# Hybrid encoder layer with product-key experts: picks read unscaled scores, slot 0 indexed first, the last two slots fetched by halves

## The diff under test

Three edits. First, the copy to SU is gone. DVE reads the scores where PE left them, in PSUM (banks 6 and 7), as soon as `sc_done` is counted. The factor `h_r` is positive and the same for all scores of a token, so it changes no order. It is applied later, as the scale of ACT's exponential and of the negated maximum. PE waits for `su_used` (DVE has read the scores of two heads before) where it waited for `sc_out`. Second, `first_picks` forms slot 0's row number from the two best keys right after MAX_INDEX, counts `idx_ready` for it, and only then forms the candidates and the numbers of slots 1 to 7. POOL waits for one count ahead of gather 0 and for a second ahead of gather 1. Third, the last two slots are fetched by four gathers of 0.52 MB in the order u126, u127, v126, v127, all of them issued behind the wait of slot 127.

```diff
+LATE = 2
...
-                act.activation(SU[h % 2][:, :, :], tiles(6 + h % 2)[:, 0:2, :], ACT.Copy, scale=h_r).then_inc(sc_out, 1)
...
-                act.activation(GEXP[:, hs], TOPC[:, hs], ACT.Exp, bias=g_nmax[:, h:h + 1], accum_out=g_sum[:, h:h + 1]
+                act.activation(GEXP[:, hs], TOPC[:, hs], ACT.Exp, bias=g_nmax[:, h:h + 1], scale=h_r, accum_out=g_sum[:, h:h + 1]
...
                 if h >= 2:
-                    pe.wait_ge(sc_out, h - 1)
+                    pe.wait_ge(su_used, h - 1)
...
-                if n == SLOTS - 1:
-                    pe.wait_ge(v_last_in, 16)
+                if n >= SLOTS - LATE:
+                    pe.wait_ge(v_last_in[n - (SLOTS - LATE)], 16)
...
-                dve.wait_ge(sc_out, 1)
+                dve.wait_ge(sc_done, 1)
                 n = FIRST_PICKS
                 for a in range(2):
-                    ins = dve.max(TOPV[:, a, 0:n], SU[0][:, a, :])
+                    ins = dve.max(TOPV[:, a, 0:n], tiles(6)[:, a, :])
                 link(ins)
-                dve.tensor_tensor(CAND[:, 0:n * n].rearrange("p (a b) -> p a b", a=n), spread(TOPV[:, 0, 0:n], 2, n),
-                                  spread(TOPV[:, 1, 0:n], 1, n), ALU.add)
                 for a in range(2):
-                    ins = dve.max_index(TOPI[:, a, 0:n], TOPV[:, a, 0:n], SU[0][:, a, :])
+                    ins = dve.max_index(TOPI[:, a, 0:n], TOPV[:, a, 0:n], tiles(6)[:, a, :])
                 link(ins)
+                dve.scalar_tensor_tensor(out=IDX[:, 0:1], in0=TOPI[:, 0, 0:1], scalar=float(KEYS), in1=TOPI[:, 1, 0:1],
+                                         op0=ALU.mult, op1=ALU.add).then_inc(idx_ready, 1)
                 dve.tensor_copy(KEYF[:, :, 0:n], TOPI[:, :, 0:n])
+                link(dve.tensor_tensor(CAND[:, 0:n * n].rearrange("p (a b) -> p a b", a=n), spread(TOPV[:, 0, 0:n], 2, n),
+                                       spread(TOPV[:, 1, 0:n], 1, n), ALU.add))
...
-                if n == 0:
-                    pool.wait_ge(idx_ready, 1)
+                if n < 2:
+                    pool.wait_ge(idx_ready, n + 1)
...
                 if n >= RING:
                     pool.wait_ge(fma, n - RING + 1)
-                if n < SLOTS - 1:
+                if n < SLOTS - LATE:
                     pool.indirect_dma_start(UV[n % RING][:, :], None, uv, bass.IndirectOffsetOnAxis(ap=IDX[:, n:n + 1], axis=0)
                                             ).then_inc(uv_in[n % RING], 16)
...
+            pool.wait_ge(last_ready, 1)
+            single = uv.rearrange("e (a d) -> (e a) d", a=2)
+            for i in range(2):
+                for j in range(LATE):
+                    ring = (SLOTS - LATE + j) % RING
+                    pool.indirect_dma_start(UV[ring][:, i * D:(i + 1) * D], None, single,
+                                            bass.IndirectOffsetOnAxis(ap=LAST[:, i, j:j + 1], axis=0)
+                                            ).then_inc(v_last_in[j] if i else uv_in[ring], 16)
```

More of the change, by code:

```diff
@@ L193, in build @@
         GEXP = at("GEXP", 164.5, [P, SLOTS])
-        SU = [at(f"SU{i}", 188 + i, [P, 2, KEYS]) for i in range(2)]
         SU2 = at("SU2", 190, [P, 2, KEYS])
@@ L201, in build @@
         ABF, KSUM = at("ABF", 198.75, [P, 2, TOPK]), at("KSUM", 199, [P, 2, TOPK])
-        LAST_F, LAST = at("LAST_F", 199.25, [P, 1]), at("LAST", 199.3125, [P, 2], U32)
+        LAST_F, LAST = at("LAST_F", 199.25, [P, LATE]), at("LAST", 199.3125, [P, 2, LATE], U32)
         UV = [at(f"UV{i}", kb, [P, 2 * D]) for i, kb in enumerate((16, 24, 48, 56, 80, 88, 112, 120))]
@@ L231, in build @@
             sem(n) for n in ("mt_tr", "mt_hi", "mt_lo", "wo_done", "h_ready", "h_root", "h_tr", "hw_out", "h_norm"))
-        q_done, q_out, sc_done, sc_out, su_used, idx_ready, top_ready, g_exp, g_ready = (
-            sem(n) for n in ("q_done", "q_out", "sc_done", "sc_out", "su_used", "idx_ready", "top_ready", "g_exp", "g_ready"))
+        q_done, q_out, sc_done, su_used, idx_ready, top_ready, g_exp, g_ready = (
+            sem(n) for n in ("q_done", "q_out", "sc_done", "su_used", "idx_ready", "top_ready", "g_exp", "g_ready"))
         dot, diag, fma, y_half, y_sq, y_bias_ready, y_root, y_norm = (
@@ L236, in build @@
         y_ready = [sem(f"y_ready{i}") for i in range(2)]
-        zeros_ready, warm, last_ready, v_last_in = (sem(n) for n in ("zeros_ready", "warm", "last_ready", "v_last_in"))
+        zeros_ready, warm, last_ready = (sem(n) for n in ("zeros_ready", "warm", "last_ready"))
+        v_last_in = [sem(f"v_last_in{i}") for i in range(LATE)]
         act_own, dve_own = sem("act_own"), sem("dve_own")
@@ L1054, in first_picks @@
                 keys_at(TOPP[:, 0:n], n, n, 3)
-                dve.scalar_tensor_tensor(out=IDX[:, 0:n], in0=KSUM[:, 0, 0:n], scalar=float(KEYS), in1=KSUM[:, 1, 0:n],
+                dve.scalar_tensor_tensor(out=IDX[:, 1:n], in0=KSUM[:, 0, 1:n], scalar=float(KEYS), in1=KSUM[:, 1, 1:n],
                                          op0=ALU.mult, op1=ALU.add).then_inc(idx_ready, 1)
@@ L1062, in picks @@
                 hs = slice(h * TOPK, (h + 1) * TOPK)
-                su = SU[h % 2]
-                dve.wait_ge(sc_out, h + 1)
-                ins = top16([su[:, a, :] for a in range(2)], [SU2[:, a, :] for a in range(2)],
+                dve.wait_ge(sc_done, h + 1)
+                ins = top16([tiles(6 + h % 2)[:, a, :] for a in range(2)], [SU2[:, a, :] for a in range(2)],
                             [TOPV[:, a, :] for a in range(2)], [TOPI[:, a, :] for a in range(2)])
@@ L1072, in picks @@
                 link(top16([CAND[:, :]], [CAND2[:, :]], [TOPC[:, hs]], [TOPP]))
-                dve.tensor_scalar(g_nmax[:, h:h + 1], TOPC[:, h * TOPK:h * TOPK + 1], -1.0, None, ALU.mult
+                dve.tensor_scalar(g_nmax[:, h:h + 1], TOPC[:, h * TOPK:h * TOPK + 1], h_r, -1.0, ALU.mult, ALU.mult
                                   ).then_inc(top_ready, 1)
@@ L1079, in picks @@
                 if h == PEER_HEADS - 1:
[L1081 to L1084, removed]
+                    link(dve.scalar_tensor_tensor(out=LAST_F[:, :], in0=KSUM[:, 0, TOPK - LATE:], scalar=float(KEYS),
+                                                  in1=KSUM[:, 1, TOPK - LATE:], op0=ALU.mult, op1=ALU.add))
+                    dve.tensor_scalar(LAST[:, 0, :], LAST_F[:, :], 2.0, None, ALU.mult)
+                    dve.tensor_scalar(LAST[:, 1, :], LAST_F[:, :], 2.0, 1.0, ALU.mult, ALU.add).then_inc(last_ready, 1)
                 dve.wait_ge(g_exp, h + 1)
@@ L1147, in _ @@
             for n in range(SLOTS):
-                if n == 0:
-                    pool.wait_ge(idx_ready, 1)
+                if n < 2:
+                    pool.wait_ge(idx_ready, n + 1)
                 elif n == TOPK // 2 or n % TOPK == 0:
-                    pool.wait_ge(idx_ready, n // TOPK + 2)
+                    pool.wait_ge(idx_ready, n // TOPK + 3)
                 if n >= RING:
                     pool.wait_ge(fma, n - RING + 1)
-                if n < SLOTS - 1:
+                if n < SLOTS - LATE:
                     pool.indirect_dma_start(UV[n % RING][:, :], None, uv, bass.IndirectOffsetOnAxis(ap=IDX[:, n:n + 1], axis=0)
                                             ).then_inc(uv_in[n % RING], 16)
[L1157 to L1163, removed]
+            pool.wait_ge(last_ready, 1)
[6 more added lines that the diff above has]
+                                            ).then_inc(v_last_in[j] if i else uv_in[ring], 16)
 def kernel(x, norm_mix_w, w_in, hgrn_lb_param, hgrn_norm_w, diff_lambda, diff_norm_w, w_out, norm_ffn_w,
```

## The program it belongs to

```
n1 = RMSNorm(x);  h = x + W_out [ HGRN2(n1) || DiffAttention(n1) ]
n2 = RMSNorm(h)                                  # scale h_r per token, then a weight
q  = n2 @ w_query                                # 8 heads x 256
s1 = q[:, :128] . sub_keys[h, 0];  s2 = q[:, 128:] . sub_keys[h, 1]      # 128 keys each
v1, i1 = top_k(s1, 16);  v2, i2 = top_k(s2, 16)
top, pos = top_k(v1[:, None] + v2[None, :], 16)  # of 256 candidates
idx = i1 * 128 + i2 at pos;   g = softmax(top)
out = sum over 8 heads x 16 picks of  g * gelu(u[idx] . n2) * v[idx]
y = RMSNorm(h + out)
```

## Where the time went without the edit

| what | us |
|---|---|
| runs, median (lowest to highest) | 705.05 (703.59 to 706.03) |
| the profiled execution, its own time | 703.37 |
| its span, first to last instruction of the slowest core (core 6) | 701.4 |
| spans of the 8 cores | 687.7 to 701.4 |
| issue of the first gather on core 6 | 286.58 |
| last matmul of slot 127 ends | 696.26 |

### One profiled run, no edit

The page is one execution under the profiler, slowest core; times in us unless marked ns, Lnnn a source line. Parts: engine busy times, 40 slices in busy tenths (PEclk is TensorE's granted clock), DMA queues, the critical chain, the costliest instruction groups (busy, mean ns, idle before and its releaser), DMA issues.

```text
span 701.4 us, 6340 instructions; the slowest of 8 cores (687.7 to 701.4 us)
## 1 busy us (share of the span) xinstructions
PE 557.6 (79%) x2060; PEld 349.8 (50%) x2060; DVE 378.9 (54%) x788; ACT 263.4 (38%) x618; POOL 193.8 (28%) x166
## 2 busy tenths in 40 slices
PE   7999999999989999758578488398497486576665
PEld 6887788988756897524134135144153132222211
DVE  3856944386545423873654754744843834734343
ACT  5836226400554551243333343333423423432324
POOL 4203003411320130423323242252153153243320
PEclk9899899899999998979979989989799799899999
DMA  8914403500350659599999999999999999999994
GB/s 224 299 41 127 113 0 84 157 1 0 81 160 7 234 148 339 163 321 334 337 339 341 332 335 340 329 346 334 324 338 339 339 334 342 333 334 333 337 342 175
DMA packets 32145, 170.70 MB, mean 243 GB/s; under 512 B 3952, under 2 KB 4464, under 8 KB 15088
## 3 DMA queue, kind: packets, MB, share of 16 engines
q0 software_dynamic: 18576, 134.23, 56.7%
q1 hardware_dynamic: 13536, 36.07, 17.3%
HBM read 169.76 MB, written 0.52 MB: 243 GB/s over the span
## 4 chain that ended last, share of the span: by engine, by line
PE 44%; DMA 37%; DVE 12%; issue 3%; ACT 3%; POOL 1%; SPq 0%; DVEq 0%; ACTq 0%; POOLq 0%
DMA UV<-uv,IDX 35%; PE PS L587 11%; PE PS L331 11%; PE PS L329 9%; PE PS L382 4%; DVE WL L839 2%; DVE JUNK L1095 1%; PE PS L490 1%; PE PS L450 1%; PE PS L522 1%; PE PS L438 1%; DMA XRAW<-x_t 1%; DMA WRAW<-w_in 1%; ACT DIAG L776 1%; DVE PROD L872 1%
## 5 line engine op out<-in xcount | busy, mean ns | idle before, releaser
L587 PE MATMUL PS<-UV,DIAG 128*128 128x512 f32 x512 | 254.7, 641 | 121.5 <-ACT DIAG L776 121.3
L1095 DVE SCALAR_TENSOR_TENSOR JUNK<-UV,N 128x1024 f32<-128x1024 f32 x128 | 155.2, 1224 | 181.9 <-DMA UV<-uv,IDX 180.4
L587 PEld LDWEIGHTS PS<-UV,DIAG 128*128 128x128 f32 x512 | 97.7, 202 | 275.9 <-ACT DIAG L776 182.6
L1155 POOL DMA_INDIRECT UV<-uv,IDX x127 | 134.2, 1057 | 285.0 <-PE PS L587 241.4
L770 ACT ACTIVATE GELU<-DOT 128x1 f32<-128x1 f32 x128 | 25.7, 201 | 196.3 <-DVE JUNK L1095 196.3
L1120 POOL TENSOR_TENSOR WL<-WRAW,WH 128x512 fp32r<-128x512 f32 x26 | 38.1, 1473 | 126.9 <-ACT WH L608 126.6
L331 PE MATMUL PS<-WH,XH 128*128 128x512 f32 x152 | 61.8, 407 | 5.9 <-DVE WL L839 3.4
L331 PE MATMUL PS<-WL,XH 128*128 128x512 f32 x152 | 60.4, 397 | 0.0
L331 PE MATMUL PS<-WH,XL 128*128 128x512 f32 x152 | 60.2, 396 | 0.0
L776 ACT ACTIVATE DIAG<-consts,COEF 128x128 f32<-128x128 f32 x128 | 51.4, 401 | 4.2
L839 DVE TENSOR_TENSOR WL<-WRAW,WH 128x512 fp32r<-128x512 f32 x30 | 33.8, 1172 | 32.0 <-ACT WH L608 31.9
(11 more groups left out here) (211 smaller groups left out, 595.5 us busy)
## 6 DMA issues: line engine op xcount, KB each, us to landing
WRAW<-w_in SPq DMA_DIRECT2D x56, 256.0 KB, 5.6
WQ<-w_q SPq DMA_DIRECT2D x4, 2048.0 KB, 19.9
XRAW<-x_t SPq DMA_DIRECT2D x16, 256.0 KB, 10.0
WO<-w_out SPq DMA_DIRECT2D x2, 2048.0 KB, 12.6
UV<-uv,IDX POOLq DMA_INDIRECT x127, 19.6
SUB<-sub_t SPq DMA_DIRECT2D x2, 512.0 KB, 11.0
masks<-level_masks SPq DMA_DIRECT2D x1, 512.0 KB, 6.1
kmask<-key_mask SPq DMA_DIRECT2D x1, 512.0 KB, 9.3
```

Of the source, the lines that this page charges most:

```text
L587: mm = pe.matmul(bank(2 + i), DIAG[n % 4][:, :], UV[n % RING][:, D + i * 512:D + (i + 1) * 512], start=False, stop=n == SLOTS - 1)
L1095: dve.scalar_tensor_tensor(out=JUNK[n % 2][:, :], in0=UV[n % RING][:, 0:D], scalar=1.0, in1=N2[:, :], op0=ALU.mult, op1=ALU.mult, accum_ou ...
L1155: pool.indirect_dma_start(UV[n % RING][:, :], None, uv, bass.IndirectOffsetOnAxis(ap=IDX[:, n:n + 1], axis=0)).then_inc(uv_in[n % RING], 16)
```

## On the chip

The kernel needs nearly the same time, 0.43% less.

The changed kernel took 701.29 us in the median of 13 runs (699.34 to 703.20), the kernel before 705.05 us in 13 runs of the same comparison. The medians are 3.8 us apart, where 3.5 less (701.6 us) was forecast. The ratio is 0.9957, its 95% interval 0.9943 to 0.9970; of 705.05 us that is 3.0 less (2.1 to 4.0). The profiled execution of the changed kernel took 700.54 us, 2.8 less than that of the kernel before.

A forecast was written before the change was run, and what follows sets the result against it. The prediction took the bytes of the gathers to bound the expert layer. 2.7 us at the start plus 0.78 at the end made 3.5 us, from 705.05 to 701.6 us, range 700.3 to 704.4.

The forecast's parts named there:

- Bytes bound the stage: Expert layer's gathers: transfer bytes set the pace, 128 gathers about 400 us; only first byte and work behind last byte count.
- Gather 0, 2.7 us earlier: Start of the expert layer: without the copy and with slot 0's number first, the whole gather stream begins 2.7 us earlier.
- The price of reading PSUM: VectorE's scans of scores in PSUM: 0.05 us an instruction, 0.10 us up to slot 0's number (ends 0 and 0.21).
- Gather 1, 1.65 us earlier: Second gather at the start: its number comes at 285.44, its issue at 286.34 instead of 287.99 us, 1.65 us earlier.
- Gather 8 stays, within 0.2: First gather that reuses a buffer: VectorE's string ends where it ended, within 0.2 us, so its issue does not move.
- the queue stays filled: Ring's first turn: 4.8 us of queue cover the 2.7 us shift, 2.1 remain; core 0 runs dry about 0.4 us.
- rival 1: Ring's first turn: engines idle until gather 8 arrives, start's gain lost, 704.3 us (in part lost, 703); chance 0.15.
- The end, 0.78 us: Last slots by halves: slot 126's matmuls start at 691.78 instead of 692.56, last matmul ends at 695.48, 0.78 us earlier.
- Rival 3: Last slots: halves cost more than their bytes, v127 1 to 2 us late, 702.5 to 703.6 us; chance 0.11.
- Rival 2: Gather ring: buffer turnaround with fixed flight sets the pace, start gains nothing, end later, 706.0 or 708.2 us; chance 0.07.
- From the first issue to the last matmul, 408.9 us: Test over the expert layer's gather stage: this distance should be 408.9 us, 0.8 less than 409.7 before.
- The sum, 3.5 us: Whole kernel: 2.7 us at the start plus 0.78 at the end, 3.5 us off 705.05, giving 701.6 us.

The follow-up runs named there:

- the first study: Changed kernel and each of its three edits alone, against the kernel before (core mean 691.16 us): 688.30; first edit 690.40, second 688.74, third 690.12.
- the third study: Changed kernel again, with one or four last slots halved, or head 0 by key halves; medians 694.34, 695.26, 697.93, 693.53 us against 697.13 before.
- e3_after: The changed kernel run again, nothing further altered, against the kernel before: median 694.34 us, ratio 0.9953 (0.9932 to 0.9973).

## Looking back

### Why the prediction was right or wrong

**Bytes bound the stage.** Right: gather 0 issued 8.0 us later cost 6.85 ± 0.64 us, where 7.2 are expected once the third edit's 0.8 is taken off. In the other direction the step gave too much. It took 2.7 us for the start. The first two edits together gave 1.8 ± 0.6 in the first study and 1.2 ± 0.3 (1.9 by medians) in the third, though gather 0 moved by 2.76. A part of the difference stands in the traces: at the ring's first turn the transfer engines of the changed kernel stood 0.3 to 0.6 us in the mean over the cores in three profiles, those of the kernel before 0.0 in two. Where the rest goes is not shown.

**Gather 0, 2.7 us earlier.** Right: 2.76. Its parts: PE to MAX came at 0.78 us behind the matmuls' start where 0.73 was taken, MAX to the end of IDX 1.36 (278.51 to 279.87), POOL 0.91 behind that.

**The price of reading PSUM.** Mis-sized, and small. The step put 0.10 us on gather 0's path, from two shapes 53 ns apart. The changed kernel's groups by shape (mean ns second):

```profile
L1013 DVE FIND_INDEX8 TOPI<-TOPV,PS 128x8 uint32<-128x128 f32 x16 | 4.5, 290 | 0.0
L1008 DVE MATCH_REPLACE8 SU<-TOPV,PS 128x128 f32<-128x128 f32 x16 | 4.4, 281 | 0.0
L1016 DVE FIND_INDEX8 TOPI<-TOPV,SU 128x8 uint32<-128x128 f32 x16 | 4.4, 285 | 0.0
L1005 DVE MAX8 TOPV<-PS 128x8 f32<-128x128 f32 x16 | 3.9, 288 | 0.1
L1011 DVE MAX8 TOPV<-SU 128x8 f32<-128x128 f32 x16 | 3.9, 285 | 0.3
```

The same operation on the same 128 columns takes 288 ns from PSUM and 285 from SBUF, or 290 and 285. From MAX to the end of IDX the path is the 1.36 us that the SBUF rows gave. The two rows that stood for the price were another operation with another count of operands. The Trainium skill ("VectorE: DVE Perf Modes", section on the TRN2 errata) would have 65 ns a scan. The trace doesn't agree: 3 to 5 ns.

**Gather 1, 1.65 us earlier.** Mis-sized: 2.31. The step took 0.90 us from the end of the IDX instruction to POOL, as at gather 0. The numbers came as reckoned, 0.27 us earlier (0.24 forecast), but POOL began 0.27 behind them (282.64 - 282.37): it had issued gather 0 just before, and was not coming out of a long wait. It changed nothing in the sum, since gather 0's bytes covered the gap.

**Gather 8 stays, within 0.2.** Mis-sized: it came 0.5 to 0.6 us earlier (core 6 and core 3), which left more cover. The step had put 0.3 of PSUM cost and 0.36 for moved instructions on VectorE; the first wasn't there. The claim resting on it, that the queue stays filled, held on core 3 (0.95 to 1.03 in the windows) and the three other cores with long spans. On the other four it failed by 0.6 to 1.0 us. The prediction had this for one core, 0.4 us, and rightly said that a core with a short span does not set the time; but in e3_after the slowest core lost 0.6 us too. So rival 1 came true in part. In full it is refuted: the second edit alone gave 2.4 ± 0.55 us.

**The end, 0.78 us.** Right in this distance: 0.79, with PE's row of three slots as the bound. In the runs the third edit was worth 1.0 ± 0.6 and 1.3 ± 0.4, compatible with 0.8. Rival 3 is refuted by the row of 12 matmuls without a pause and by halves that landed 1.2 to 1.3 us apart. Rival 2's sign, last flights of 17 us or more, is absent: they were 13.8 to 14.6. The Trainium skill's fixed 2.0 us for each DMA ("DMA: Bandwidth & Descriptors", section "Anatomy of one DMA") would have put the end later by as much. The trace does not agree: with one gather more the end came 0.79 us earlier.

**From the first issue to the last matmul, 408.9 us.** Wrong as a test. On core 3 it was 693.20 - 280.78 = 412.4 us, more than the 409.7 of before. The step assumed that a profile repeats to under 1 us over 400. The rate alone, 334 GB/s on this core and 336 on that of before, is worth 2.4 of the 3.5 us that are missing.

**The sum, 3.5 us.** Right within the errors, and somewhat high: the first comparison gave 3.8 by medians and 3.0 (2.1 to 4.0) by its ratio, the third study 2.8 by medians (697.13 to 694.34) and 2.5 by core means, the first study 2.9. That it fits so well owes something to luck. In the third study the start gave less than its 2.7 us and the end more than its 0.78.

### What to carry to other kernels

Where a long stage runs at the speed of its transfers, the only gains left are ahead of the first byte and behind the last one, and both add to the result. The first of them counts only as far as the buffers last: look on every core, not on the slowest alone, whether the transfer engines still have work when the first buffer comes free. Measure such gains as local distances in the trace, since the stage between can differ from one execution to the next by as much as they are worth. Splitting last transfers so that the work behind them starts earlier pays as long as the consumer finds work without a break: two slots gained about 1 us, four cost 3.7 more than two, for the most part with a tensor engine that stood and came back at the lower clock. Before a price is put on a new operand location, look for the same operation at both places, not for the nearest shape.

### What was not expected of the hardware

PE stood for 3.24 us at the very end, and the next stretch ran at a granted clock of 0.50: 9.93 us for 16 matmuls, 0.62 each, where the row of 12 in the changed kernel had 0.45. On core 4 of the same execution it stood 2.10 and 0.31 us, the granted clock stayed at 1.00, and 12 matmuls took 5.42 us. POOL began a gather 0.27 us behind the numbers when it had just issued one, and 0.91 when it came out of 29 us of waiting. And the rate of the gathers, with the same bytes in the same order, was 333 to 336 GB/s on every core in the first pair of profiles and 336 to 339 in the twelve later ones, on three chips.
